# One matmul for attention values and softmax sums, and a reciprocal by Ln and Exp on ScalarE

## The diff under test

The values of a head now stand in SBUF in 192 columns per pair of heads: 64 of head 0, 64 of ones, 64 of head 1. One matmul with 128 of these columns as weights gives values and sums of one head in one bank, so a pair of heads takes two matmuls per k in place of four. Bank pX0 holds values of head 0 in partitions 0 to 63 and its sums in 64 to 127; bank pX1 holds sums and then values of head 1. A new step `a_rec` on ScalarE makes Ln of the sums in two instructions of 64 partitions, then exp(-x) of both in one. `a_norm` on VectorE becomes two multiplications of 64 partitions. Its place in the order is at the end of the stage that `a_rec` begins. The small tiles R1, R3 and rows share memory to make room for the wider values, whose ones are set once at the start.

```diff
-                unit = [(0, ("score", T, r, k)), (1, ("mask", T, r, k)), (3 + wait, ("pv", T, r, k))]
-                units.append(unit + ([(4, ("a_norm", T, r))] if i == len(ks) - 1 else []))
+                units.append(unit + ([(4, ("a_rec", T, r)), (4.5, ("a_norm", T, r))] if i == len(ks) - 1 else []))
...
+        R1rows = sb("R1rows", [36, 512], F32)
+        R1, rows = R1rows[0:4, :], R1rows[32:36, :]
-        Vr = sb("Vr", [128, 2 * 4 * 512], BF16)
+        Vr = sb("Vr", [128, 2 * 4 * 4 * 192], BF16)
-        R3 = sb("R3", [4, 512], F32)
+        R3 = R2
...
+        def values(slot, kt, h, n=128):
+            return Vp[0:n, slot, kt, h // 2, 64 * (h % 2):64 * (h % 2) + 128]
...
                     if first:
                         take("X0", a_num, t, r)
-                        take("X1", a_div, t, r)
-                    for bank in range(2):
-                        for hh in range(2):
-                            h = 2 * r + hh
-                            i = pe.i.matmul(pX[bank][HALF[hh], 128 * j0:128 * (j0 + n)],
-                                            lhsT=ones64[:] if bank else Vv[:, slot, kt, h * 64:(h + 1) * 64],
-                                            rhs=probs(k)[:, hh, :], start=first, stop=last, skip_group_check=True)
+                        take("X1", a_num, t, r)
+                    for hh in range(2):
+                        i = pe.i.matmul(pX[hh][:, 128 * j0:128 * (j0 + n)], lhsT=values(slot, kt, 2 * r + hh),
+                                        rhs=probs(k)[:, hh, :], start=first, stop=last, skip_group_check=True)
...
+                elif name == "a_rec":
+                    r, = a
+                    n = a_view(T, r)[0]
+                    act.wait_ge(pv_part, t, r, *((7,) if T.kind == "p" else ()))
+                    act.wait_free(a_free[t, r])
+                    for hh in range(2):
+                        i = act.i.activation(out=scr_a[HALF[hh], 0:n], in_=pX[hh][HALF[1 - hh], 0:n], func=AF.Ln)
+                    i.then_inc(*a_ln.up(t, r))
+                    act.wait_ge(a_ln, t, r)
+                    act.i.activation(out=scr_a[:, 0:n], in_=scr_a[:, 0:n], func=AF.Exp, scale=-1.0).then_inc(*a_div.up(t, r))
...
                 elif name == "a_norm":
                     r, = a
-                    dve.wait_ge(pv_part, t, r, *((7,) if T.kind == "p" else ()))
-                    dve.wait_free(a_free[t, r])
-                    n, out, num, gated = a_view(T, r)
-                    dve.i.reciprocal(out=scr_a[:, 0:n], in_=pX1[:, 0:n]).then_inc(*a_div.up(t, r))
+                    n = a_view(T, r)[0]
                     dve.wait_ge(a_div, t, r)
-                    dve.i.tensor_tensor(out=gated, in0=num, in1=gated, op=ALU.mult).then_inc(*a_num.up(t, r))
+                    for hh in range(2):
+                        i = dve.i.tensor_tensor(out=scr_a[HALF[hh], 0:n], in0=pX[hh][HALF[hh], 0:n], in1=scr_a[HALF[hh], 0:n], op=ALU.mult)
+                    i.then_inc(*a_num.up(t, r))
```

More of the change, by code:

```diff
@@ L117, in v3, with by_head @@
     return ap.rearrange("p (a b) -> p a b", a=a)
+def by_head(ap):
+    return ap.rearrange("p (r e c) -> p r e c", r=4, e=2)
 def bc(ap, shape, axis):
@@ L200, in a_steps @@
         out += [[("cache", T, j, tk)] for tk in range(4)]
-        out += [[("score", T, j)], [("pv_s", T, j)], [("a_norm", T, j)], []]
+        out += [[("score", T, j)], [("pv_s", T, j)], [("a_rec", T, j), ("a_norm", T, j)], []]
     return out
@@ L336, in build_program @@
         scr_a = sb("scr_a", [128, 512], F32)
-        rows = sb("rows", [4, 512], F32)
+        R1rows = sb("R1rows", [36, 512], F32)
+        R1, rows = R1rows[0:4, :], R1rows[32:36, :]
         stage = sb("stage", [128, 1024], F32)
@@ L348, in build_program @@
         KTr = sb("KTr", [128, 2 * 4 * 512], BF16)
-        Vr = sb("Vr", [128, 2 * 4 * 512], BF16)
+        Vr = sb("Vr", [128, 2 * 4 * 4 * 192], BF16)
         PT = sb("PT", [128, 40 * 128], BF16)
         vmk = PT[:, 0:384]
-        ones64 = sb("ones64", [128, 64], BF16)
         haT = sb("haT", [128, 4 * 512], BF16)
@@ L360, in build_program @@
         mixT = sb("mixT", [128, 8 * 512], BF16)
-        R1 = sb("R1", [4, 512], F32)
         R2 = sb("R2", [4, 512], F32)
-        R3 = sb("R3", [4, 512], F32)
+        R3 = R2
         ones4 = sb("ones4", [4, 128], F32)
@@ L395, in build_program @@
         KTv = KTr[:].rearrange("p (s r t) -> p s r t", s=2, r=4)
-        Vv = Vr[:].rearrange("p (s j c) -> p s j c", s=2, j=4)
+        Vp = Vr[:].rearrange("p (s j r c) -> p s j r c", s=2, j=4, r=4)
+        Vv = Vr[:].rearrange("p (s j r b c) -> p s j r b c", s=2, j=4, r=4, b=3)[:, :, :, :, 0:3:2, :]
         PTs = PT[:, 0:640].rearrange("p (e r t q) -> p e r t q", e=2, r=4, t=5)
@@ L481, in build_program @@
         cv_done = signal("cv_done")
+        a_ln = signal("a_ln")
+        a_div = signal("a_div")
         thg_done = signal("thg_done")
@@ L521, in build_program @@
         p_mask = signal("p_mask")
-        a_div = signal("a_div")
         haT_done = signal("haT_done")
@@ L584, in a_view @@
             if T.kind == "p":
-                return 512, haTv[:, r, :], pX0[:, :], scr_a[:, :]
+                return 512, haTv[:, r, :], scr_a[:, :]
             c0 = T.subs[r]["c0"]
-            return 64, haTv[:, :, c0:c0 + 16], v3(pX0[:, 0:64], 4), v3(scr_a[:, 0:64], 4)
+            return 64, haTv[:, :, c0:c0 + 16], v3(scr_a[:, 0:64], 4)
         def last_haT(t):
@@ L662, in tensor_program @@
                             i = pe.i.matmul(pb[:, c4 * 3:(c4 + 1) * 3], lhsT=rows[0:3, c4 * 128:(c4 + 1) * 128],
-                                            rhs=ident_f[0:3, 0:3], start=True, stop=True)
+                                            rhs=ident_f[32:35, 32:35], start=True, stop=True)
                         i.then_inc(*head_full.up(t, gi, hf))
@@ L757, in tensor_program @@
                         pb = fill((t, "n_in", j), n_in, t, j)
-                        pe.i.matmul(pb[:, 0:4], lhsT=rows[0:4, 0:128], rhs=ident_f[0:4, 0:4], start=True, stop=True).then_inc(
+                        pe.i.matmul(pb[:, 0:4], lhsT=rows[0:4, 0:128], rhs=ident_f[32:36, 32:36], start=True, stop=True).then_inc(
                             *n_full.up(t, j, "in"))
@@ L827, in tensor_program @@
                     pe.wait_ge(v_done, t, "av", T.nsub - 1)
-                    pe.wait_ge(setup_p, "ones64")
+                    pe.wait_ge(setup_p, "ones")
                     if first:
                         take("X0", a_num, t, r)
-                        take("X1", a_div, t, r)
-                    for bank in range(2):
-                        for hh in range(2):
-                            h = 2 * r + hh
-                            i = pe.i.matmul(pX[bank][HALF[hh], 128 * j0:128 * (j0 + n)],
-                                            lhsT=ones64[:] if bank else Vv[:, slot, kt, h * 64:(h + 1) * 64],
-                                            rhs=probs(k)[:, hh, :], start=first, stop=last, skip_group_check=True)
+                        take("X1", a_num, t, r)
+                    for hh in range(2):
+                        i = pe.i.matmul(pX[hh][:, 128 * j0:128 * (j0 + n)], lhsT=values(slot, kt, 2 * r + hh),
+                                        rhs=probs(k)[:, hh, :], start=first, stop=last, skip_group_check=True)
                     i.then_inc(*pv_part.up(t, r, k))
@@ L872, in tensor_program @@
                     take("X0", a_num, t, j)
[L873 to L882, removed]
+                    take("X1", a_num, t, j)
+                    for r in range(4):
+                        for tk in range(5):
+                            for hh in range(2):
+                                n = 128 if tk < 4 else 16
+                                i = pe.i.matmul(pX[hh][:, r * 16:(r + 1) * 16],
+                                                lhsT=values(tk // 4, tk if tk < 4 else j, 2 * r + hh, n),
+                                                rhs=PTs[0:n, hh, r, tk, :], start=(tk == 0), stop=(tk == 4),
+                                                skip_group_check=True)
                     i.then_inc(*pv_part.up(t, j))
@@ L1081, in scalar_program @@
                     act.wait_ge(pv_part, *((t, j - 1) if j else last_probs(t - 1)))
-                    act.i.activation(out=Vv[:, 0, tk, :], in_=stage[:, 512:1024], func=AF.Copy).then_inc(*cv_done.up(t, j, tk))
+                    act.i.activation(out=Vv[:, 0, tk], in_=by_head(stage[:, 512:1024]), func=AF.Copy).then_inc(*cv_done.up(t, j, tk))
                 elif name == "score":
@@ L1261, in vector_program @@
                     else:
-                        dve.i.tensor_tensor(out=Vv[0:n, T.slot, j, :], in0=pb[0:n, :], in1=btok[0:n, 512:1024],
+                        dve.i.tensor_tensor(out=Vv[0:n, T.slot, j], in0=by_head(pb[0:n, :]), in1=by_head(btok[0:n, 512:1024]),
                                             op=ALU.add).then_inc(*v_done.up(t, nm, j))
@@ L1433, in gpsimd_program @@
```

(4 more changed lines are left out.)

## The program it belongs to

```python
def attend(q, k, v, dist, valid, rel_bias):
    bias = rel_bias[:, jnp.clip(dist, -REL_CLIP, REL_CLIP) + REL_CLIP].astype(jnp.float32)
    s = jnp.einsum("bqhd,bkhd->bhqk", q, k, preferred_element_type=jnp.float32) * (A_HEAD_DIM ** -0.5) + bias
    if valid is not None:
        s = jnp.where(valid, s, -jnp.inf)
    p = jax.nn.softmax(s, axis=-1)
    return jnp.einsum("bhqk,bkhd->bqhd", p.astype(v.dtype), v)
...
    u_a = jnp.einsum("btc,cd->btd", h_a * jax.nn.silu(az), w_ba)
```

## Where the time went without the edit

| | before |
|---|---|
| time, median of 3 runs | 2008.14 us (2003.99 to 2014.59) |
| profiled execution, own time | 2001.24 us |
| its span on the slowest core | 1999.7 us |
| granted TensorE clock of that core | 0.871 |
| PE busy | 1473.9 us, 74% |
| DVE busy | 969.1 us, 48% |
| ACT busy | 774.8 us, 39% |
| DVE reciprocal, line 1388 | 34 times, 108.3 us |
| the same line's share of the chain that ended last | 5% |
| PE matmuls "pv" with ones, line 835 | 448, 75.9 us |
| ACT table loads ahead of Tanh, line 1016 | 10 |
| ACT table loads ahead of Ln, line 1036 | 9 |

### Profiler output for the unedited kernel

The page is one execution under the profiler, slowest core; times in us unless marked ns, Lnnn a source line. Parts: engine busy times, 40 slices in busy tenths (PEclk is TensorE's granted clock), DMA queues, the critical chain, the costliest instruction groups (busy, mean ns, idle before and its releaser), DMA issues.

```text
span 1999.7 us, 27066 instructions; the slowest of 8 cores (1978.9 to 1999.7 us)
## 1 busy us (share of the span) xinstructions
PE 1473.9 (74%) x8032; PEld 669.9 (33%) x8032; DVE 969.1 (48%) x1775; ACT 774.8 (39%) x1615; POOL 304.8 (15%) x410
## 2 busy tenths in 40 slices
PE   0565576878888888766956667788878887878677
PEld 0222332333333333432423343333333333333223
DVE  2433483357534762256325444763475347723442
ACT  2325351265325642245213326432554255424331
POOL 1002112211131012000210021013111310131011
PEclk9978698998899899787976869899989988999779
DMA  2575158731244223332453353124412442134214
GB/s 85 116 162 153 54 127 168 218 120 64 85 158 161 83 85 121 115 112 104 148 172 138 116 194 129 64 89 174 159 64 85 158 158 85 69 132 158 90 43 147
DMA packets 56805, 243.08 MB, mean 122 GB/s; under 512 B 7436, under 2 KB 11316, under 8 KB 36536
## 3 DMA queue, kind: packets, MB, share of 16 engines
q1 hardware_dynamic: 55704, 223.45, 32.9%
q0 software_dynamic: 960, 17.90, 5.1%
HBM read 236.89 MB, written 40.17 MB: 139 GB/s over the span
## 4 chain that ended last, share of the span: by engine, by line
PE 35%; DVE 21%; DMA 16%; issue 12%; ACT 8%; POOL 5%; DVEq 1%; SPq 1%; ACTq 0%; POOLq 0%
DMA wscr<-w_all 7%; DVE sb_scr_a L1388 5%; PE ps_pB L700 4%; PE ps_pB L890 4%; PE ps_pA L890 3%; PE ps_pX L835 3%; DVE sb_cacc L1228 3%; DMA sb_ybuf<-x_p 3%; POOL sb_mixT L1529 3%; PE ps_pA L700 2%; PE ps_pTG L890 2%; PE ps_pB L718 2%; PE ps_pA L917 1%; DMA y_p<-sb_ybuf 1%; DVE sb_stage L1412 1%
## 5 line engine op out<-in xcount | busy, mean ns | idle before, releaser
L700 PE MATMUL ps_pB<-sb_hT,sb_wbuf 128*128 128x512 bf16 (+1 forms) x896 | 228.2, 404 | 10.6 <-DVE sb_scr_a L1266 3.7
L700 PE MATMUL ps_pA<-sb_hT,sb_wbuf 128*128 128x512 bf16 (+1 forms) x848 | 200.9, 382 | 23.5 <-DMA sb_wbuf<-wscr 19.4
L1228 DVE SCALAR_TENSOR_TENSOR sb_cacc<-sb_zbuf,sb_cw,sb_cacc 128x512 f32<-128x512 bf16 (+1 forms) x240 | 156.6, 661 | 46.1 <-ACT sb_zbuf L998 30.7
L835 PE MATMUL ps_pX<-sb_PT,sb_Vr 128*64 128x512 bf16 (+1 forms) x448 | 81.2, 351 | 70.2 <-DVE sb_scr_a L1390 51.4
L700 PEld LDWEIGHTS ps_pB<-sb_hT,sb_wbuf 128*128 128x128 bf16 x896 | 84.3, 108 | 120.3 <-issue 61.7
L1525 POOL TENSOR_TENSOR sb_haT<-sb_scr_a,sb_GA 128x512 bf16<-128x512 f32 (+1 forms) x34 | 41.6, 1223 | 509.9 <-DVE sb_scr_a L1390 509.9
L700 PEld LDWEIGHTS ps_pA<-sb_hT,sb_wbuf 128*128 128x128 bf16 x848 | 76.1, 103 | 122.8 <-issue 57.8
L1529 POOL TENSOR_TENSOR sb_mixT<-sb_stage 128x512 bf16<-128x512 f32 (+1 forms) x72 | 83.0, 1152 | 212.4 <-DVE sb_stage L1412 159.8
L890 PE MATMUL ps_pB<-sb_hT,sb_wbuf 128*128 128x512 bf16 (+1 forms) x424 | 105.9, 398 | 8.7 <-ACT sb_thg L1103 7.0
L1076 ACT ACTIVATE sb_PT<-ps_pSS 128x1024 bf16<-128x1024 f32 (+1 forms) x112 | 81.1, 724 | 75.7 <-PE ps_pSS L815 54.2
L1388 DVE RECIPROCAL sb_scr_a<-ps_pX 128x512 f32<-128x512 f32 (+1 forms) x34 | 108.3, 3185 | 1.2 <-PE ps_pX L835 0.9
(11 more groups left out here) (258 smaller groups left out, 2814.0 us busy)
## 6 DMA issues: line engine op xcount, KB each, us to landing
sb_wbuf<-wscr SPq DMA_DIRECT2D x153, 1024.0 KB, 4.9
wscr<-w_all POOLq DMA_DIRECT2D x17, 1024.0 KB, 11.8
sb_xin<-x_p SPq DMA_DIRECT2D x32, 512.0 KB, 5.8
sb_ybuf<-x_p SPq DMA_DIRECT2D x64, 256.0 KB, 5.4
y_p<-sb_ybuf SPq DMA_DIRECT2D x64, 256.0 KB, 3.9
v_p<-sb_scr_a SPq DMA_DIRECT2D x8, 256.0 KB, 2.2
k_p<-sb_scr_a SPq DMA_DIRECT2D x8, 256.0 KB, 2.1
sb_stage<-ck SPq DMA_DIRECT2D x8, 256.0 KB, 4.1
```

What stands on the lines that cost most here:

```text
L700: i = pe.i.matmul(pb[:, 0:NT], lhsT=wv8[ws][:, kc, c4 * 128:(c4 + 1) * 128], rhs=hTv[:, kc, 0:NT], start=(kc == 0), stop=(kc == 7))
L835: i = pe.i.matmul(pX[bank][HALF[hh], 128 * j0:128 * (j0 + n)], lhsT=ones64[:] if bank else Vv[:, slot, kt, h * 64:(h + 1) * 64], rhs=probs ...
L1228: i = dve.i.scalar_tensor_tensor(out=acc[:, c], in0=z, scalar=cw[:, 4 * ch + jt:4 * ch + jt + 1], in1=acc[:, c], op0=ALU.mult, op1=ALU.add)
```

## A guess before measuring

The prediction took the normalisation chain between pairs of heads, which TensorE waits for, as the bound. Longer chains, 16 to 26 us, plus 5 us of ScalarE delay after VectorE's relief, gave 2032 us, range 2003 to 2058.

## Measured

Slower: a run takes 0.64% more time than it did.

| | before | after |
|---|---|---|
| time, median | 2008.14 us | 2021.74 us |
| ratio, 95% interval | | 1.0064 (1.0049 to 1.0078) |
| profiled execution, own time | 2001.24 us | 2018.7 us |
| span on the slowest core | 1999.7 us | 2017.2 us |
| PE busy | 1473.9 us | 1456.8 us |

The kernel became 13.6 us slower. Four of the fifteen executions of the changed kernel fell into a slower state, at a lower TensorE clock on one die, that the kernel before shows too in some executions: medians count them and ratios leave them out, so where the two differ the ratio is the surer, and here it makes 12.9 us.

The account below looks back on a forecast made before the run.

Parts of the forecast that it names:

- The normalisation between two pairs of heads sets the end: Between two pairs of heads, TensorE may not write value and sum banks until normalisation has read them; such waits cost 51.4 us.
- the new chain is 0.5 to 0.8 us longer in each of 32 pairs: Normalisation between pairs: 4.35 us against 4.04 us, plus two engine hops and ScalarE queueing; 16 to 26 us in all.
- One table load ahead of each Ln and one ahead of the next Tanh: On ScalarE, Tanh of the convolution comes between any two pairs, so loads of 1.28 us are expected, one inside the chain.
- Halving the number of matmuls brings nearly nothing: Value and sum matmuls on TensorE: four of 64 columns run in pairs, about 0.42 us, like two of full width.
- ScalarE's 136 us more of work cost 5 us besides the chain: ScalarE gains 4.25 us per pair, partly delaying Exp, Tanh and evictions that feed TensorE: 5 us after VectorE's relief.
- Little of VectorE's relief is free: VectorE swaps 32 reciprocals for 32 multiplications, about -85 us busy, but still waits in order for ScalarE's result.
- The sum, +24 us: Whole kernel: 16 to 26 us of longer chains plus 5 us of ScalarE delay, predicted as 2032 us.
- The strongest way to the other side: VectorE does masks and convolution while ScalarE normalises; half of 85 us comes off, about 1985 us; faster by over 0.5%: 0.14.

## Looking back

### Why the prediction had the direction and, roughly, the size

The kernel became 13.6 us slower, 2008.1 to 2021.7 us. **The main cause, shown:** the merged matmuls put the sums of the two heads of a pair in different banks and halves, so that the changed kernel does Ln and multiplication in two halves each, in the chain that TensorE waits for. In a kernel that has the reciprocal on ScalarE and the old matmuls, this split alone took the time from 1984.8 to 2044.1 us, 59 us: in the attention, TensorE's idle time grew by 29 us and, at a lower granted clock (0.885 to 0.848), its busy time for the same matmuls by 22 us. It used up both gains of the change: the reciprocal moved to ScalarE with everything in one bank makes the kernel 24 us faster than before (ratio 0.987), and the merged matmuls with the old normalisation make it 15 us faster (ratio 0.992), or 22 us between the split kernel and the changed one. Step after step that is 2008 - 24 + 59 - 22 = 2021 us. This sum closes by itself, since each term is the difference of two measured kernels; what stands apart from it is the merged matmuls' gain of 15 us measured beside the kernel before. The chain is as dear as this because of the table loads in it and around it: with Identity in place of Ln, which removes 68 of 90 loads, the changed kernel took 1972.2 us, 49.5 us less, and was faster than before.

Point by point:

- *The normalisation between two pairs of heads sets the end; the new chain is 0.5 to 0.8 us longer in each of 32 pairs, 16 to 26 us.* Right. TensorE's idle time for it went from 51.4 to 74.1 us, 22.7 us more, and in the traced boundary from 2.84 to 3.48 us. It is fewer and longer waits than was thought: 20 of the 34 normalisations made TensorE wait before and 22 after, on the slowest core, on average 2.6 and 3.4 us. That TensorE's granted clock can be lower behind a longer wait had no term: in the traced boundary it was 1.00 for the next 3 us before and 0.50 after.
- *One table load ahead of each Ln and one ahead of the next Tanh.* Right: 34 and 34 more, 1.283 us each. The Trainium skill, "ScalarE: Activation LUTs", section "Table sets: the hidden batching unit", has Exp in one set with Tanh and in another with Ln; the trace agrees, no load stands between Ln and the Exp behind it. The same page of the Trainium skill, section "What ACT_TABLE_LOAD costs", gives about 1283 ns for the load, as measured here, and a drain of about 1380 ns beside it. The trace doesn't show that drain: an Exp ends at 1505.43, the load runs from 1505.44 to 1506.72, and Ln starts at 1506.74.
- *Halving the number of matmuls brings nearly nothing, since the 64-column ones run in pairs side by side.* Wrong, and the step that failed is the reasoning from one row: 0.42 us for four matmuls of 512 columns in a full tile was carried over to all sizes and all tiles. The merged matmuls alone made the kernel 15 us faster, and TensorE was busy 13.8 us less in the attention. Of the 10.0 us by which the attention stretches shrank, 3.2 us lie in the tile of the short streams, with its matmuls of 16 columns, and 4.2 us in the tile ahead of it and the last one; in the six other tiles it was 2.6 us, nearly nothing as predicted.
- *ScalarE's 136 us more of work cost 5 us besides the chain, after VectorE's relief.* The term was mis-sized. The same Ln and Exp on a scratch buffer, with nobody waiting for them, made the kernel 16 us slower (ratio 1.0080; 19.5 us by the medians); with Identity for Ln, so without the loads, it was level with before (ratio 0.9989, 0.9970 to 1.0008). So it was not the work but the loads, which come ahead of the Exp and Tanh that feed TensorE.
- *Little of VectorE's relief is free, because it waits in order for ScalarE.* The trace bears it out in the changed kernel: VectorE was 82 us less busy and 97.2 us of waiting in front of the multiplications. How much the relief is worth where the chain is short was not measured apart from the chain: the kernel with the reciprocal alone moved gained 24 us from both together.
- *The sum, +24 us.* The terms, 16 to 26 us and 5 us, make 21 to 31 us, so 24 lies inside them and not at their middle. It came out at +13.6 us. Two errors stood against each other: a gain of 15 us that was taken for nothing, and a cost of 16 us that was taken for 5. That they nearly cancel is luck. Added to the longer wait of 22.7 us they make 24 us and not 13.6 us: the three were measured in different kernels and overlap in time.
- *The strongest way to the other side, VectorE working through masks and convolution while ScalarE normalises.* It didn't happen in the changed kernel, where VectorE stood for ScalarE's Exp. With the sums in one bank the faster side was reached, by a chain that is shorter than the old one, 3.4 us in place of 4.1 us (1474.20 to 1477.60 in that trace), with whatever VectorE's relief adds.

### What to carry to other kernels

When an operation is moved to another engine, cost the form that the new layout forces on it: here an instruction over 64 partitions took as long as one over 128 (Ln 0.570 and 0.575 us), so a layout that saves TensorE instructions but spreads an operand over two banks can double each step of the chain behind it. Count the table loads that a function from another set brings to a ScalarE that alternates with it, those inside the chain and those that delay what stands behind. A wait of TensorE costs its length and, where the granted clock is lower after it, more on top: the split cost 29 us of idle time and 22 us of slower work. A row of one shape in one tile doesn't speak for the others.

### What the runs showed of the hardware

- **A reciprocal on VectorE against Ln and Exp on ScalarE.** 128 x 512 fp32 from PSUM took 3.35 us on VectorE; Ln and Exp of the same size took 0.60 and 0.63 us, and with a table load of 1.28 us they were still 0.84 us shorter.
- **Half the partitions, the same time.** Ln of 64 x 512 took 0.570 us on average, of 128 x 512 0.575 us; the multiplication 0.661 and 0.664 us. The Trainium skill, "VectorE: DVE Perf Modes", section "Why `tensor_reduce` can't reduce along partition axis", describes VectorE's 128 lanes as independent pipelines along the free dimension, which the two times of the multiplication agree with.
- **ScalarE took work for nothing, but not loads.** Beside the old normalisation it took 62 us of extra instructions between the pairs for nothing (41% busy, ratio 0.9989), while 87 us of table loads added to them, there and ahead of later Tanhs, cost 18 us (ratio 1.0080).
- **Behind a wait that was 1.3 us longer the clock was half.** TensorE was busy up to both waits; after 1.35 us of idling it was granted the full 2.4 GHz, after 2.65 us 1.2 GHz. The length of the wait alone doesn't sort these cases: behind one of 2.84 us in the kernel before, the granted clock was 1.00 for 3 us, and behind one of 2.47 us that came 3.9 us after the end of the 1.35 us one, in the same kernel, it was 0.50.
